# One over the softmax sums: exp(-ln) of 512 columns on ScalarE in place of four reciprocals on VectorE

**Profiler page.** One profiled execution on the slowest core, in us unless ns is written; L12 is line 12 of the kernel. 1 busy time (PEld: TensorE's weight loads), 2 busy tenths in 40 slices (PEclk: granted clock), 3 DMA queues, 4 the chain that ended last, 5 costly groups with the idle time before them and its releaser, 6 DMA issues.

```text
span 3215.7 us, 47464 instructions; the slowest of 8 cores (3196.8 to 3215.7 us)
## 1 busy us (share of the span) xinstructions
PE 2887.0 (90%) x16308; PEld 1293.3 (40%) x16308; DVE 1720.7 (54%) x1852; ACT 894.4 (28%) x902; POOL 741.0 (23%) x735
## 2 busy tenths in 40 slices
PE   4989989899799988999889999889998898999996
PEld 1434434344344444444433444334443433444443
DVE  4564433544365554446756677543675657633433
ACT  2121211321132123542323242344422323121211
POOL 0110224120313034342431231233412122001102
PEclk9999999999999999999999999989999998999998
DMA  9796776364634546557464533565466432643422
GB/s 213 177 211 172 162 169 174 101 150 158 174 109 146 149 136 173 175 164 220 145 187 125 158 122 129 168 180 183 128 217 195 132 127 87 224 145 109 163 85 80
DMA packets 195322, 500.20 MB, mean 156 GB/s; under 512 B 34100, under 2 KB 60468, under 8 KB 193524
## 3 DMA queue, kind: packets, MB, share of 16 engines
q1 hardware_dynamic: 143972, 366.34, 35.1%
q0 software_dynamic: 51120, 130.83, 18.2%
HBM read 415.78 MB, written 143.07 MB: 174 GB/s over the span
## 4 chain that ended last, share of the span: by engine, by line
PE 71%; DVE 8%; DMA 7%; issue 6%; ACT 5%; POOL 1%; SPq 1%; DVEq 0%; ACTq 0%; POOLq 0%
PE ps L875 40%; PE ps L886 21%; PE ps L946 3%; PE ps L981 2%; PE ps L910 2%; DMA kns<-big 2%; ACT big L1066 1%; PE ps L918 1%; DMA big<-x 1%; DMA big<-cats 1%; ACT big L1044 1%; DVE big L1125 1%; DMA vs<-big 1%; ACT big L1036 1%; DVE big L1254 1%
## 5 line engine op out<-in xcount | busy, mean ns | idle before, releaser
L875 PE MATMUL ps<-big 128*128 128x512 bf16 x7240 | 1659.0, 388 | 66.0 <-DVE big L1104 18.8
L875 PEld LDWEIGHTS ps<-big 128*128 128x128 bf16 x7240 | 705.3, 100 | 966.0 <-issue 194.0
L886 PE MATMUL ps<-big 128*128 128x512 bf16 x3168 | 710.0, 384 | 5.2 <-DVE big L1111 2.7
L1094 DVE SCALAR_TENSOR_TENSOR big<-big,ps 128x1024 f32<-128x1024 f32 x198 | 241.3, 1219 | 510.0 <-ACT big L1036 509.7
L886 PEld LDWEIGHTS ps<-big 128*128 128x128 bf16 x3168 | 307.4, 99 | 386.7 <-issue 36.8
L1066 ACT ACTIVATE big<-ps 128x1024 bf16<-128x1024 f32 x288 | 294.2, 1022 | 543.4 <-PE ps L946 543.2
L1036 ACT ACTIVATE big<-ps 128x1024 f32<-128x1024 f32 x198 | 202.8, 1024 | 803.4 <-PE ps L875 754.0
L1235 DVE TENSOR_TENSOR big<-big 128x1024 bf16<-128x1024 bf16 x288 | 270.2, 940 | 207.6 <-ACT big L1066 207.2
L1111 DVE SCALAR_TENSOR_TENSOR big<-ps,big 128x1024 f32<-128x1024 f32 x144 | 176.0, 1223 | 374.6 <-PE ps L886 374.5
L1104 DVE TENSOR_TENSOR big<-big,ps 128x1024 bf16<-128x1024 f32 x198 | 240.0, 1212 | 179.2 <-PE ps L875 149.5
L1254 DVE RECIPROCAL big<-big 128x128 f32<-128x128 f32 x256 | 233.7, 933 | 7.0 <-DVE big L1242 0.5
(11 more groups left out here) (78 smaller groups left out, 1677.1 us busy)
## 6 DMA issues: line engine op xcount, KB each, us to landing
big<-c_gu SPq DMA_DIRECT2D x176, 512.0 KB, 4.1
big<-c_d SPq DMA_DIRECT2D x128, 352.0 KB, 3.9
big<-x SPq DMA_DIRECT2D x40, 512.0 KB, 6.4
big<-x SPq DMA_DIRECT2D x8, 2048.0 KB, 17.2
x1s<-big SPq DMA_DIRECT2D x32, 512.0 KB, 5.9
big<-vs POOLq DMA_DIRECT2D x32, 512.0 KB, 7.2
big<-c_wout SPq DMA_DIRECT2D x32, 512.0 KB, 6.0
big<-x1s SPq DMA_DIRECT2D x8, 2048.0 KB, 12.7
```

Source lines behind the costliest of these rows:

```text
L875: ins = e.matmul(out=PS(b + t, [[1, TT]]), lhsT=A16(wo + dc * 256, [[1, P]]), rhs=A16(oh + (dc * SUP + t * TT) * 2, [[1, TT]]), start=(dc ...
L886: ins = e.matmul(out=PS(b + t, [[1, TT]]), lhsT=A16(o_w[it["slot"]] + q * 256, [[1, P]]), rhs=A16(o_act + (q * SUP + t * TT) * 2, [[1, TT] ...
L1094: e.scalar_tensor_tensor(out=fl(o_th), in0=fl(o_th), scalar=1.0, in1=PS(b, [[1, SUP]]), op0=ALU.add, op1=ALU.mult).then_inc(v_r, 1)
```

**Old kernel.**

| what | value |
|---|---|
| measured, median of 3 | 3223.66 us |
| the profiled execution's own time | 3217.43 us |
| its span on the slowest core | 3215.7 us |
| TensorE (PE) busy | 2887.0 us, 90% |
| VectorE (DVE) busy | 1720.7 us, 54% |
| ScalarE (ACT) busy | 894.4 us, 28% |
| GpSimd (POOL) busy | 741.0 us, 23% |
| granted TensorE clock, mean by core | 0.957 to 0.962 |

**Task.**

```python
x = x + 0.5 * swiglu(rms_norm(x, g1), w_gate1, w_up1, w_down1)
h = rms_norm(x, g_mix); proj = h @ w_in
# group A: 8 query heads, 2 key heads, rotary, |i-j| <= 128, a sink logit a head
# group B: 8 heads, (window, dilation) = (128,1), (512,4), (2048,16), rotary
s = where(valid, q @ k.T / 8, -inf); m = max(s)
p = exp(s - m); den = sum(p) (+ exp(sink - m) in group A)
o = (p @ v) / den                      # <- one over den is what the change forms elsewhere
# group B: the three patterns merged with weights softmax(m + log(den))
x = x + concat(A, B) @ w_out
x = x + 0.5 * swiglu(rms_norm(x, g2), w_gate2, w_up2, w_down2)
out = rms_norm(x, g_final)
```

**Patch.** The four reciprocals of 128 columns of a unit, which stood in three successive ticks on VectorE, become one item R in the tick after the unit's E: on ScalarE the logarithm of the 512 sums in place, then the exponential of minus that. M comes one tick later, as before, and waits for ScalarE's counter instead of VectorE's.

```diff
--- before.py
+++ after.py
@@ -326,9 +326,8 @@
                 if self.units[u][0] == "P":
                     self.later.append([dict(k="O2S", u=u)])
                 else:
-                    out.append(dict(k="R", u=u, i=0))
-                    self.later.append([dict(k="R", u=u, i=1), dict(k="R", u=u, i=2)])
-                    self.later.append([dict(k="R", u=u, i=3), dict(k="M", u=u)])
+                    self.later.append([dict(k="R", u=u)])
+                    self.later.append([dict(k="M", u=u)])
         if due:
             for it in due[0]:
                 out.append(it)
@@ -671,6 +670,7 @@
             u_cat[u] = (ea, ed)
         elif k == "R":
             it["ea"], it["ed"] = u_cat[it["u"]]
+            it["n"] = nm
         elif k == "M":
             u = it["u"]
             nm += 1
@@ -822,7 +822,7 @@
         v_rt = sem("vrt"); q_r = sem("qr"); s_out = [sem("out0"), sem("out1")]; s_vst = [sem("vst%d" % q) for q in range(3)]
         s_kq = [sem("kq0"), sem("kq1")]; s_v8 = [sem("v80"), sem("v81")]; s_v5 = [sem("v50"), sem("v51")]
         s_ka = [sem("ka0"), sem("ka1")]; s_lo = [sem("lo0"), sem("lo1")]; s_ost = [sem("ost0"), sem("ost1")]; s_cat = [sem("cat0"), sem("cat1")]
-        p_s = sem("ps_"); a_p = sem("ap"); v_m = sem("vm"); p_pv = sem("ppv"); a_e = sem("ae"); v_e = sem("ve"); v_rc = sem("vrc"); v_u = sem("vu")
+        p_s = sem("ps_"); a_p = sem("ap"); v_m = sem("vm"); p_pv = sem("ppv"); a_e = sem("ae"); v_e = sem("ve"); a_rc = sem("arc"); v_u = sem("vu")
         a_es = sem("aes"); a_kn = sem("akn"); s_kn = sem("kn")
 
         ones = A16(o_ones, [[1, P]])
@@ -1064,6 +1064,13 @@
                     if n >= 3:
                         e.wait_ge(p_pv, n - 2)
                     e.activation(out=A16(o_p[n % 3], [[1, SUP]]), in_=PS(4, [[1, SUP]]), func=AF.Exp, scale=0.125).then_inc(a_p, 1)
+                elif k == "R":
+
+                    da = A32(o_d[it["u"] % 2], [[1, TT]])
+                    e.wait_ge(v_e, it["ed"])
+                    e.activation(out=da, in_=da, func=AF.Ln).then_inc(a_rc, 1)
+                    e.wait_ge(a_rc, 2 * it["n"] + 1)
+                    e.activation(out=da, in_=da, func=AF.Exp, scale=-1.0).then_inc(a_rc, 1)
                 elif k == "E" and it["un"][0] != "B":
                     u = it["u"]
                     e.wait_ge(p_pv, it["pv"])
@@ -1248,13 +1255,9 @@
                             e.wait_ge(s_ost[u % 2], it["ost_w"])
                         e.tensor_scalar(out=A32(o_d[u % 2], [[1, TT]]), in0=PS(7, [[1, TT]]), scalar1=A32(o_sink + it["un"][1] * 4, [[1, 1]]),
                                         scalar2=None, op0=ALU.add).then_inc(v_e, 1)
-                elif k == "R":
-                    da = A32(o_d[it["u"] % 2] + it["i"] * 512, [[1, P]])
-                    e.wait_ge(v_e, it["ed"])
-                    e.reciprocal(out=da, in_=da).then_inc(v_rc, 1)
                 elif k == "M":
                     u = it["u"]
-                    e.wait_ge(v_rc, 4 * it["n"])
+                    e.wait_ge(a_rc, 2 * it["n"])
                     if it["un"][0] == "A":
                         e.wait_ge(a_e, it["ea"])
                     if it["cat_w"]:
```

**Forecast.** TensorE, busy 90%, was taken to bound the kernel. Minus 12, plus 12, plus 13, with 5 of slack, was summed as about 10 to 15 us slower: 3235 us, range 3207 to 3262.

**Outcome.** Run time stayed within half a per cent, down by 0.28%.

The changed kernel took 3217.41 us (median of 15 runs) against 3226.56 us (15 runs) for the kernel before beside it: the ratio is 0.9972, 95% interval 0.9961 to 0.9983, so it is faster by about 9 us.

A forecast was written before the change was run, and what follows sets the result against it.

The forecast's parts named there:

- a gain of 12 us: TensorE's first PV matmuls of a unit wait 31.7 us for VectorE's sums; a third to a half, 10 to 15 us, comes back.
- losses of 12, 13 and 5: Added TensorE time: 12 us from tanh loads, 13 from score matmuls' waits, 5 of slack lost elsewhere in ScalarE's order.
- What bounds the kernel: TensorE bounds where the change acts, busy 90% of the span, each short wait counting; VectorE and ScalarE have room on average.
- 5 of slack: Lost elsewhere in ScalarE's order: 5 us.
- The number of loads: On ScalarE, 45 to 55 more pairs of table loads, 1.28 us a load, about 130 us.
- Gate products released late by a tanh with a load: A tanh starts 1.28 us later, freeing its PSUM bank later; 50 loads at 0.2 to 0.3 us make 10 to 15 us.
- Longer waits of the score matmuls for the softmax exponential: Of 30 TensorE waits, 49.2 us in all, a third grow by 1.3 us: about 13 us.
- The pair's own work: On ScalarE, a logarithm and an exponential of 512 columns for each of 64 units, 0.60 and 0.63 us: 79 us.
- The strongest way to the other side: VectorE's backlog also delays norms and gate products, loads hide behind 3.6 us beats: 3208 us; faster overall had chance 0.27.

**Why the prediction was wrong on the sign.**

The forecast was 10 to 15 us slower; the kernel became about 9 us faster (0.9972, interval 0.9961 to 0.9983). The measured time, 3217.41 us, lies in the forecast range of 3207 to 3262 us, and the sum behind its middle was wrong: a gain of 12 us against losses of 12, 13 and 5. These terms do not even make 10 to 15 but 18 us slower, near 3242 us and not 3235.

**The main cause.** Taking 234 us of reciprocals off VectorE is worth about 22 us, and the new table loads of ScalarE give back about 17. With neither the reciprocals nor the new pair the mean span of a core was 3187.3 us against 3209.8 before (minus 22.5). With the pair on ScalarE but no second table it was 3186.1. With the logarithm, and so 62 more loads, it was 3203.3. With reciprocals and pair both, it was 3233.4 (plus 23.6). The change is two effects, 0.7% and 0.5% of the time, and what is left, 4.7 and 6.5 us in the mean span (two sets of runs) and 9 in the slowest core's time, is their small difference. That difference is the clock: in the timed runs TensorE lost 133.8 us a core to its lower clock before, and 128.5 and 127.9 in the changed kernel, while the rest of the span stayed at 3076.0 against 3076.7 and 3075.5 us.

**Two steps failed, and it took both to turn the sign.** The measured gain of 22.5 us with the forecast loss of 30 would still be slower by 7 or 8 us, and the forecast gain of 12 with the measured loss of 17 slower by 5.

**What bounds the kernel.** TensorE, busy 90%, its waits counting: that held. 234 us less on VectorE moved the end by a tenth of that, and 157 us more on ScalarE did not bound it either.

**The gain, forecast 10 to 15 us, measured 22.5: the first step that failed.** I looked at one group of waits alone, the first PV matmuls (probabilities times values) of an attention unit waiting for VectorE to empty the sums of the unit before (31.7 us), and gave back a third to a half of it. Two things were wrong with this. First, the relief of these waits is small and the relief elsewhere larger: as a mean of eight cores they fell from 30.6 to 27.7 us with reciprocals and pair both gone, and the waits of the score matmuls for the softmax exponential, which I had counted only as a loss, fell from 50.4 to 44.8. All waits together fell by 11 us. Second, the sum had no term for the clock. One wait for VectorE, 2.4 us long, was followed by a stretch of 3.4 us at 1.2 GHz on all 8 cores of the kernel before, and on all 8 with reciprocals and pair both. Wherever the reciprocals were gone the same wait was 0.5 to 1.7 us long, and no core's clock fell there. In the traces the time lost to the lower clock went from 134.4 to 122.6 us, 12 less, which with the 11 makes about the 22.5 measured. Over the timed runs it is 9.9 us (standard error 1.7) for the clock and so 12.6 for the rest. With the pair of exponentials and no reciprocals it is 8 and 15. The granted clock, full before that wait, at 1.2 GHz behind it and full again, agrees with a sentence of the Trainium skill, "TensorE: Matmul & The Clock Gate", section "What's actually happening": "the default state is throttled, and activity releases the throttle."

**The loss, forecast about 30 us in all (12, 13 and 5 of slack), measured about 17: the second step that failed.** With the reciprocals kept it measured 23.6 us, but the change as made takes them away, and then it is 16 to 19 us, against the kernel with neither or the one with two exponentials. Why the same pair costs less there, no run shows. By parts:
- The number of loads was put at 90 to 110 more; it is 62 (51 to 113), as only 36 of 64 logarithms and 31 more tanhs had to load, and 5 norms no longer do. The Trainium skill, "ScalarE: Activation LUTs", section "Rules for kernel authors", has "Group by table-set; do all of one set before switching". The runs agree: 113 loads instead of 51, at 1.283 us each, cost about 17 us of time, where as many activations without a second table cost none.
- Gate products released late by a tanh with a load were put at 10 to 15 us. These waits went from 12.9 us without the new loads to 16.3 and 16.6 with them: 3.5 us. So more of them were hidden than the forecast allowed; it had most hide behind the score and PV matmuls between two beats.
- Longer waits of the score matmuls for the softmax exponential were put at 13 us: 44.5 us without the loads, 49.3 and 48.2 with them, 4 us. One is shown by the timeline: 1.35 became 2.62 us where two attention steps follow one gate beat.
- The rest of the 17 us is spread over other waits (all together 302.2 without the loads, 315 to 320 with them; about 3.5 more at the norms' matmuls and 3 at the first PV) and the clock (125.6 us lost without them, 128.5 and 127.9 with them, within the scatter): the last attention segment has two stretches at 1.2 GHz, on 6 to 8 cores each, that only the kernels with the new loads have. The changed kernel's two traces are on average 9.4 us ahead of the kernel before where that one is at 2650 us, and 2.1 us ahead at 2830; the two kernels without the loads are 20 to 22 us ahead at both.
- The pair's own work, 80.5 us, costs nothing that can be measured (3186.1 against 3187.3 us, standard error of the difference 2.4).

**The strongest way to the other side.** The prediction named it as VectorE's backlog also delaying norms and gate products, with the loads hidden behind the beats, and gave it 3208 us. VectorE's backlog did delay more, but not there: with reciprocals and pair gone the waits for norms shrank by 0.8 us and those for gate products by 1.3, of 11. Half of the relief of the waits, 5.6 us, came at the score matmuls. And the loads did not hide.

**What stays open.** The shares of waits and clock are known to 2 or 3 us from the timed runs; a single trace is worse, as the changed kernel's own two differ by 4 us in the clock's. That the waits cause the lowered stretches is read from their order in the traces and from the places that come and go on nearly all cores; no run set a wait of a chosen length. Nor is it shown how the reciprocals' lateness reaches the softmax exponential and so the score matmuls.

**What to carry to other kernels.**

Price an engine that is not the bound by what its in-order queue makes the bound engine wait, over all lines, and then add the clock: here, with the reciprocals gone and nothing put in their place, 10 us came back from the clock beside 12.5 from the rest. When work moves to ScalarE, count the table switches against the order of items, not the columns: 62 loads cost 17 us, 80 us of activations nothing. An expression that stays in the table already there would have kept nearly the whole gain, as the kernel with two exponentials shows by its time, though that one does not compute one over the sums.

**What the runs showed of the hardware.**

- A load of a table took 1.283 us in all 113 cases, and the activation behind it began 1.29 us after the load began. "ScalarE: Activation LUTs" of the Trainium skill, in "What ACT_TABLE_LOAD costs", gives 1283 ns for the load, which agrees, and about 2.66 us for a whole switch with a drain; here no drain is seen, neither in the 1.29 us nor ahead of a load (36 of them began within 0.2 us of the end of ScalarE's instruction before), and the measurement decides.
- Waits of the same place that differ by about 1 us had another clock behind them, and that nearly alike on all cores. After the 2.4 us wait near 1737 us it fell to 1.2 GHz on 8 of 8 cores, after 1.7 us or less at the same place on none; near 2749 us after 2.62 us on 8 of 8 in the first trace of the changed kernel and on 7 of 8 in the second, after 1.35 us on none. In all, TensorE of the kernel before, 90% busy, lost 133.8 us a core to the lower clock, 4.2% of its span.
- A VectorE reciprocal of 128 columns takes 944 ns, a product of 512 columns 690 ns: four of the one are 3.8 us, against 1.26 us for logarithm and exponential of 512 columns on ScalarE.
